# Router shift products and two rotary turns one tile later, small turns between the products of larger tiles

## The diff under test

In the plan of PSUM tiles the turns `rT` of (qa, 0, 3) and (qr, 0, 3) come one projection tile later, `shift 0` comes behind `attn_o (1, 2)`, and `shift 1` behind `attn_o (1, 3)`. The 16 turns of `b1` are made in four parts between the blocks of `ret_o (0, 2)`, ahead of blocks 1, 3, 5 and 7, and the 8 products of `shT` in four parts in the same way in `attn_o (0, 3)`. The banks of the tiles behind follow from the new order.

```diff
--- before.py
+++ after.py
@@ -121,7 +121,7 @@
             for t in TILES_OF[kind]:
                 slots.append((kind, c, t))
                 if kind in ("qa", "ka", "qr", "kr"):
-                    wait = 3 if (kind, c, t) in (("qa", 0, 3), ("qr", 0, 2)) else 2
+                    wait = {("qa", 0, 3): 4, ("qr", 0, 2): 3, ("qr", 0, 3): 3}.get((kind, c, t), 2)
                     after.setdefault(s + wait, []).append((("rT", kind, c, t), "act"))
                 s += 1
 
@@ -156,9 +156,9 @@
         plan += sorted(after.get(n, []), key=lambda x: order.get(x[0][0], 4))
     plan += [(("b1", 0), "act")]
     plan += [(("ret_o", c, t), "dve") for c in range(2) for t in (2, 3)]
-    plan += [(("attn_o", 0, 2), "dve"), (("shT",), "act"), (("attn_o", 0, 3), "dve"), (("shift", 0), "dve")]
-    plan += [(("attn_o", 1, 2), "dve"), (("shift", 1), "dve"), (("yT", 0, 0), "dve"), (("yT", 1, 0), "dve")]
-    plan += [(("attn_o", 1, 3), "dve"), (("yT", 0, 1), "dve"), (("ada", 4), "act"), (("ada", 5), "act")]
+    plan += [(("attn_o", 0, 2), "dve"), (("shT",), "act"), (("attn_o", 0, 3), "dve")]
+    plan += [(("attn_o", 1, 2), "dve"), (("shift", 0), "dve"), (("yT", 0, 0), "dve"), (("yT", 1, 0), "dve")]
+    plan += [(("attn_o", 1, 3), "dve"), (("shift", 1), "dve"), (("yT", 0, 1), "dve"), (("ada", 4), "act"), (("ada", 5), "act")]
     plan += [(("yT", 1, 1), "dve"), (("out", 0, 2), "dve"), (("out", 0, 3), "dve")]
     plan += [(("uT", 0, 0), "act"), (("uT", 1, 0), "act"), (("out", 1, 2), "dve")]
     plan += [(("uT", 0, 1), "act"), (("logits", 0), "dve"), (("rank", 0), "dve"), (("out", 1, 3), "dve")]
@@ -169,6 +169,9 @@
 
 BETWEEN = {("out", 1, 2): {4: [("uT", 0, 0), ("uT", 1, 0)]},
            ("out", 1, 3): {4: [("uT", 0, 1)], 5: [("logits", 0)], 7: [("rank", 0)]}}
+
+SMALL = {("ret_o", 0, 2): {k: [("b1", k // 2)] for k in (1, 3, 5, 7)},
+         ("attn_o", 0, 3): {k: [("shT", k // 2)] for k in (1, 3, 5, 7)}}
 
 PLAN = psum_plan()
 OPEN = [("proj", "qa", 0, 2), ("proj", "qa", 0, 3), ("proj", "qr", 0, 2), ("proj", "qr", 0, 3)]
@@ -1515,9 +1518,30 @@
                     last = three(ps, hi[:, k0 + k, cols], lo[:, k0 + k, cols], n, k, start and k == 0, stop and k == KB - 1)
                 return last
 
+            def small_tile(name, q):
+
+                ps = bank_of(name)
+                if name[0] == "b1":
+                    if q == 0:
+                        pe.wait_ge(in_b1, 16)
+                    pairs = b1_rows[:].rearrange("e (h c q s) -> e h c q s", h=2, c=OUT_BLOCKS, s=4)
+                    for n in range(4 * q, 4 * q + 4):
+                        h, kk = divmod(n, KB)
+                        last = pe.transpose(ps[:, n * E:(n + 1) * E], pairs[:, h, kk // 4, :, kk % 4], ident[0:E, 0:E])
+                else:
+                    if q == 0:
+                        pe.wait_ge(gates_summed, KB)
+                    for k in range(2 * q, 2 * q + 2):
+                        last = pe.matmul(ps[:, k:k + 1], sums[0][:, D:][:, feature(k)], ones[:, 0:1],
+                                         start=True, stop=True)
+                if q == 3:
+                    last.then_inc(psum_full, 1)
+
             def router_tile(name):
 
-                if name[0] == "uT":
+                if name[0] in ("b1", "shT"):
+                    small_tile((name[0],) if name[0] == "shT" else ("b1", 0), name[1])
+                elif name[0] == "uT":
                     _, t, j = name
                     pe.wait_ge(u_ready, 2 * j + t + 1)
                     tile(name, lambda ps: turn(ps, [u2[:, t, feature(4 * j + k)] for k in range(4)]))
@@ -1691,10 +1715,8 @@
                     was_read(pe, ("ro", h, 1))
                     tile(name, lambda ps: turn(ps, [g[:, t, (2 * b + j) * P:(2 * b + j + 1) * P]
                                                     for j in range(2) for t in range(2)]))
-                elif kind == "b1":
-                    pe.wait_ge(in_b1, 16)
-                    pairs = b1_rows[:].rearrange("e (h c q s) -> e h c q s", h=2, c=OUT_BLOCKS, s=4)
-                    tile(name, lambda ps: turn(ps, [pairs[:, h, kk // 4, :, kk % 4] for h in range(2) for kk in range(KB)]))
+                elif kind in ("b1", "shT"):
+                    start_tile(name)
                 elif kind == "ret_o":
                     _, col, t = name
                     if t == 3:
@@ -1708,7 +1730,8 @@
                             def emit(ps):
                                 return product(ps, oH, oL, CHUNK_OF[("ret_o", 2 * col + kh)], cols, k0=KB * kh,
                                                start=kh == 0, stop=kh == 1,
-                                               blocks_of=(oL_ready, 0, 4) if (col, t_) == (0, 2) else None)
+                                               blocks_of=(oL_ready, 0, 4) if (col, t_) == (0, 2) else None,
+                                               between=SMALL.get(nm, {}) if kh == 0 else {})
                             if kh == 0:
                                 last = tile(nm, emit, signal=False)
                                 if t_ == 3:
@@ -1718,20 +1741,12 @@
                 elif kind == "attn_o":
                     _, c_, t = name
                     tile(name, lambda ps: product(ps, aH, aL, CHUNK_OF[("attn_o", c_)], slice((t - 2) * P, (t - 1) * P),
-                                                  blocks_of=(oL_ready, 4, 4) if (c_, t) == (0, 2) else None))
+                                                  blocks_of=(oL_ready, 4, 4) if (c_, t) == (0, 2) else None,
+                                                  between=SMALL.get(name, {})))
                 elif kind == "yT":
                     _, t, j = name
                     pe.wait_ge(y_ready, 2 * j + t + 1)
                     tile(name, lambda ps: turn(ps, [gate_r[:, t, (4 * j + k) * P:(4 * j + k + 1) * P] for k in range(4)]))
-                elif kind == "shT":
-                    pe.wait_ge(gates_summed, KB)
-
-                    def emit(ps):
-                        for k in range(KB):
-                            last = pe.matmul(ps[:, k:k + 1], sums[0][:, D:][:, feature(k)], ones[:, 0:1],
-                                             start=True, stop=True)
-                        return last
-                    tile(name, emit)
                 elif name == ("shift", 0):
                     was_read(pe, ("shT",))
                     pe.wait_ge(in_late, 64)
```

## What the kernel has to compute

```python
def reference(x, c, ctx, ...):
    mod = silu(c) @ w_ada + b_ada
    sh1, sc1, g1, sh2, sc2, g2 = jnp.split(mod[:, None, :], 6, axis=-1)
    h = modulate(x, norm1, sh1, sc1)
    qr, kr, vr, gr, qa, ka, va, gate_r, gate_a = split_in_proj(h @ w_in)
    ...
    q_r = apply_rope(split_heads(qr, RET_HEADS), *rope_ret)
    q_a = apply_rope(rms_norm(split_heads(qa, ATTN_HEADS), attn_q_norm), *rope_attn)
    ...
    y = sigmoid(gate_r) * (ret_branch @ w_ret_o) + sigmoid(gate_a) * (attn_branch @ w_attn_o)
    x = x + g1 * (y @ w_out)
    t = modulate(x, norm2, sh2, sc2)
    logits = t @ w_router + b_router          # top 4 of 32 experts by token
    # each expert: a = t @ w1[e] + b1[e]; clamped SwiGLU; @ w2[e] + b2[e]; weighted sum
    return x + g2 * expert_sum
```

## Baseline

| what | before |
|---|---|
| median of 3 runs | 1462.93 us (1456.36 to 1466.04) |
| profiled execution, its own time | 1456.37 us |
| span of the profiled execution | 1454.6 us |
| TensorE matmul busy | 1377.3 us (95%) |
| VectorE busy | 513.9 us (35%) |
| ScalarE busy | 326.5 us (22%) |
| weight products L1501, L1502, L1503 (x416 each) | 171.2, 162.0 and 162.4 us |
| expert products L1821 and L1839 | 465.6 and 230.3 us |
| chain that ended last, by engine | PE 67%, DMA 28%, DVE 2% |
| moved by DMA | 491.88 MB, mean 338 GB/s |

### Profiler output for the unedited kernel

One profiled execution on the slowest core, in us unless ns is written; L12 is line 12 of the kernel. 1 busy time (PEld: TensorE's weight loads), 2 busy tenths in 40 slices (PEclk: granted clock), 3 DMA queues, 4 the chain that ended last, 5 costly groups with the idle time before them and its releaser, 6 DMA issues.

```text
span 1454.6 us, 16699 instructions
## 1 busy us (share of the span) xinstructions
PE 1377.3 (95%) x6378; PEld 729.0 (50%) x6378; DVE 513.9 (35%) x979; ACT 326.5 (22%) x535; POOL 62.4 (4%) x43
## 2 busy tenths in 40 slices
PE   6899999999999999999999999989899898989997
PEld 4687677878788764334343434333343342423332
DVE  3755545545577733222213112221221222112212
ACT  4745755424553322001010101001010010100000
POOL 0230033003000000000000000000000000000000
PEclk9999999999999999999999999999999999999999
DMA  9813312244678899999999999999999999999996
GB/s 355 317 59 116 116 58 95 80 167 151 223 269 301 332 371 403 412 429 426 429 428 429 428 429 428 428 428 428 429 428 428 428 429 428 428 429 428 427 428 279
DMA packets 67181, 491.88 MB, mean 338 GB/s; under 512 B 6048, under 2 KB 6688, under 8 KB 40224
## 3 DMA queue, kind: packets, MB, share of 16 engines
q1 hardware_dynamic: 67136, 491.27, 82.0%
HBM read 490.21 MB, written 1.05 MB: 338 GB/s over the span
## 4 chain that ended last, share of the span: by engine, by line
PE 67%; DMA 28%; DVE 2%; issue 1%; ACT 1%; SPq 1%; DVEq 0%; ACTq 0%
PE bank L1821 18%; DMA wx<-in_w_exp_in 16%; DMA wx<-in_w_exp_out 11%; PE bank L1839 9%; PE bank L1501 8%; PE bank L1503 8%; PE bank L1502 8%; PE bank L1798 3%; PE bank L1868 3%; PE bank L1686 2%; PE bank L1588 2%; PE bank L1850 1%; PE bank L1662 1%; PE bank L1674 1%; PE bank L1649 1%
## 5 line engine op out<-in xcount | busy, mean ns | idle before, releaser
L1821 PE MATMUL bank<-wx,xg 128*64 128x512 f32 x2048 | 465.6, 598 | 29.2 <-DMA wx<-in_w_exp_in 27.1
L1821 PEld LDWEIGHTS bank<-wx,xg 128*64 128x64 f32 x2048 | 141.7, 137 | 315.2 <-issue 291.6
L1839 PE MATMUL bank<-wx,act_t 128*64 128x512 f32 x992 | 230.3, 599 | 15.5 <-DMA wx<-in_w_exp_out 15.3
L1501 PE MATMUL bank<-wh,hH 128*128 128x512 f32 x416 | 171.2, 411 | 0.9 <-DVE hL L1041 0.9
L1503 PE MATMUL bank<-wh,hL 128*128 128x512 f32 x416 | 162.4, 390 | 0.0
L1502 PE MATMUL bank<-wl,hH 128*128 128x512 f32 x416 | 162.0, 389 | 0.0
L931 ACT ACTIVATE a_sb<-bank 128x512 f32<-128x512 f32 x32 | 19.1, 598 | 609.7 <-PE bank L1821 609.7
L1839 PEld LDWEIGHTS bank<-wx,act_t 128*64 128x64 f32 x992 | 67.7, 136 | 139.9 <-issue 135.4
L963 DVE TENSOR_TENSOR wl<-raw,wh 128x2048 fp32r<-128x2048 f32 x54 | 122.0, 2294 | 39.0 <-ACT wh L685 39.0
L1419 DVE COPY a_sb<-bank 128x512 f32<-128x512 f32 x32 | 22.1, 692 | 249.7 <-PE bank L1821 249.7
L685 ACT ACTIVATE wh<-raw 128x2048 fp32r<-128x2048 f32 x54 | 100.7, 1907 | 38.8 <-PE bank L1503 32.0
(11 more groups left out here) (242 smaller groups left out, 1171.9 us busy)
## 6 DMA issues: line engine op xcount, KB each, us to landing
wx<-in_w_exp_in SPq DMA_DIRECT2D x128, 2048.0 KB, 37.2
wx<-in_w_exp_out SPq DMA_DIRECT2D x62, 2048.0 KB, 37.2
raw<-in_w_in SPq DMA_DIRECT2D x38, 1024.0 KB, 7.4
raw<-in_w_ada SPq DMA_DIRECT2D x16, 1024.0 KB, 4.9
raw<-in_w_ada SPq DMA_DIRECT2D x16, 512.0 KB, 11.9
raw<-in_w_ret_o SPq DMA_DIRECT2D x8, 1024.0 KB, 9.0
raw<-in_w_attn_o SPq DMA_DIRECT2D x4, 1024.0 KB, 8.9
raw<-in_w_out SPq DMA_DIRECT2D x4, 1024.0 KB, 7.6
```

Source lines behind the costliest of these rows:

```text
L1501: pe.matmul(ps[:], hi, wh[wslot][:, kk, :], start=start, stop=False)
L1821: last = pe.matmul(banks[4 + c][half * HALF:(half + 1) * HALF, :], xg[:, k, place_in_trio(u), :], wx[slot_of(m)][:, at_:at_ + CW], start=k ...
L1839: last = pe.matmul(banks[6][half * HALF:(half + 1) * HALF, :], acts[:, 4 * c + s, :], wx[slot_of(m)][:, s * D + half * CW:s * D + (half + ...
```

## Forecast, written ahead of the run

TensorE was taken to set the pace where the change acts, DMA the end. Gains of 2.8 + 1.5 + 2.0 - 1.1 = 5.2 us, two thirds (3.5 us) passing, gave 1459.5 us, range 1453 to 1466 us.

## On the chip

The edit hardly moved the run time (-0.27%).

The kernel after takes 1452.85 us in the median of 22 runs (1450.51 to 1455.45). The kernel before, run beside it, takes 1456.61 us in the median of 22 runs (1452.11 to 1466.04), where its first three runs, which are among them, had given 1462.93 us. The ratio is 0.9973, with a 95% interval of 0.9965 to 0.9982: 3.8 us faster. The profiled execution after took 1452.39 us with a span of 1450.6 us, against 1454.6 us. TensorE was busy for 1376.6 us (before 1377.3 us), and the chain is 68% PE and 28% DMA (before 67% and 28%).

The account below looks back on a forecast made before the run.

Parts of the forecast that it names:

- the time to start from: Whole kernel: the 1462.93 us median of three runs before, from which the forecast took 3.5 us.
- The bias turns: 16 small expert-bias turns, spread through ret_o (0, 2): about 2.0 us gained on TensorE, about 1.1 us given back.
- The wait for the split of o: At ret_o: split's first quarter ends about 419.1 us, TensorE is free at 418.0; gives about 1.1 us back.
- The fall of the clock: Behind the bias turns: granted clock 0.66 over 5 us, 16 matmuls instead of 24, about 2 us lost; spreading avoids it.
- The rotary turns: Turn of qa tile 3: its 2.81 us wait for VectorE's rotary product goes one projection tile later, gaining 2.8 us.
- The shift products: Ahead of the first shift product: the 1.53 us wait goes with attn_o(1, 2) between, gaining 1.5 us.
- Two thirds pass to the end: From TensorE's 5.2 us gain to the kernel's end: some is met again at later waits, leaving 3.5 us.
- The reading that DMA sets the end: Behind TensorE's early stretch: DMA engines at 429 GB/s from 650 us on set the end.
- The rival of a slower kernel: At ret_o(0, 2): late bias tile delays VectorE's split to about 432 us; with clock falling, about 1466 us; no separate chance.

## Afterwards

### Why the prediction was wrong

**The main cause of the gain.** The change moves two rotary turns one projection tile later, so TensorE no longer stands idle for 2.81 us before the first of them. With that part alone the kernel took 1451.55 us against 1457.49 us (ratio 0.9967, interval 0.9955 to 0.998), and the trace shows the stretch with the turns 3.16 us shorter. The whole change brought, as far as these intervals tell, no more than that part alone (1456.61 to 1452.85 us, ratio 0.9973, interval 0.9965 to 0.9982): the rest of it is a gain of 1.62 us at the shift products and a loss of 0.92 us at the bias turns, by the profiles. The 5.9 us of that part alone are more than the trace shows for the wait. Part of the rest is, as far as the runs tell, that the clock falls less often: the mean granted clock of an execution is 0.998 in the median with the turns moved and 0.996 in the kernel before.

**The step that failed for the range: the time to start from.** The prediction said 1459.5 us, with a range of 1453 to 1466 us, and 1452.85 us was measured, 0.15 us below it. The prediction took 3.5 us off 1462.93 us, the median of three runs from 1456.36 to 1466.04 us. Over 22 runs the kernel before has a median of 1456.61 us. The forecast difference of 3.4 us was close to the measured 3.8 us; taken from 1456.61 us it would have given about 1453 us. The rows had a sign of it: the profiled execution took 1456.37 us, 6.6 us below the median of three. The low end of the range was drawn without asking how uncertain three runs leave the start. What makes a run of this kernel slow or fast is for the most part the clock: in 40 further runs of the kernel before, 1453.55 us stands beside a mean granted clock of 1.000 and 1464.36 us beside 0.990, and between them the time grows by about 1.05 us for each 0.001 (a line through the 40 runs, correlation -0.92).

**The size of the difference was right by luck: two errors cancelled.** The prediction summed 5.2 us on TensorE and let two thirds pass to the end. TensorE gained 3.85 us in the profile by the stretches that the change touches (3.15 - 0.92 + 1.62), and all of it passed.

- *The bias turns, forecast as a gain of 2.0 - 1.1 = 0.9 us.* This term had the wrong sign. In the profiles compared, the stretch from the `ada` products to the end of `attn_o (0, 2)` grew from 54.54 to 55.46 us. The wait for the split of o was foreseen at 1.1 us and came at 1.27 us. What was left out is the price of the parts. As one block the 16 turns take 2.03 us. In four parts between large products they take 4 x 0.82 = 3.3 us, with the changeovers: from the start of one part to the start of the next it is 2.18 us, of which six products at 0.227 us are 1.36 us. The fall of the clock was put at 2.0 us, though the row read for it, 16 products instead of 24 over 5 us, gives 1.7 us; two profiles with and two without it, otherwise equal in this stretch, put it at 1.6 us. It was also counted as if it came each time. With the turns as one block the stretch took 54.5 us in two profiles, where the clock fell, and 52.9 us in two others, where it did not; with the four parts it took 55.5 us in both profiles. So the spread costs 0.9 us against an execution with the fall and 2.5 us against one without; of the 2.5 us the wait is about half and the parts are the other half. The kernel before with only the bias turns spread took 1460.37 us against 1457.76 us (ratio 1.0021, interval 1.0007 to 1.0035), and the changed kernel with the turns in one block again took 1449.69 us against 1457.49 us (ratio 0.9945, interval 0.9928 to 0.9962, four runs), better than the full change.
- *The rotary turns, forecast at 2.8 us.* Right in mechanism and near in size: the wait is gone and the stretch is 3.15 us shorter. It is worth more than that on average, as the 2.8 us wait is in some executions followed by about 3 us at half the clock. Two of the four profiles that still had the wait show it, with 1.5 us lost between there and the `ada` products. The kernel before's own profile happened to be one of the others.
- *The shift products, forecast at 1.5 us.* Right: 1.62 us, and 1.71 us in the trace with this part alone, whose time does not tell a gain from none (1454.77 us against 1457.49 us, interval 0.9967 to 1.0002). The wait of 1.53 us went, and the spread of the `shT` products added nothing.
- *Two thirds pass to the end.* Wrong: all passes. The first expert product came 4.12 us earlier and the span was 4.0 us shorter. With 24 products more on TensorE ahead of `ret_o` the two moved by 21.5 and 21.6 us, and the time by the 20.3 us that these products take. From the first expert product to the end it was 922.7 to 923.2 us in seven of the eight profiles. The reading that DMA sets the end was right, but TensorE decides when its stream is full: each buffer is loaded again only when TensorE has used it, so the stream runs just as much earlier. Its last transfer was issued at 1401.76 us before and at 1397.57 us after, 4.19 us earlier.

**The rival of a slower kernel.** The prediction named a way to 1466 us: a bias tile that is full late delays ScalarE's next rounding and so VectorE's next split, until TensorE waits for it at about 430 us. This is in the trace up to the last step: ScalarE did evict the bias tile late, at 423.98 us, and VectorE's split started only at 426.48 us. Its first half was done at about 428.7 us. TensorE needed it at about 430.1 us (an estimate: 415.89 us and two tiles of 24 products at 0.227 us, with the four parts of 0.82 us), and its timeline shows no wait there; the four parts themselves had held TensorE back.

What stays open is how often the clock falls in each place: eight profiles show seven falls ahead of the experts, in five places, each behind a wait or a run of small turns, and seven of the eight show one more in the first expert, behind a wait of 1.51 us. Why the full change and its variant with the bias turns in one block differ by 3.2 us in their medians, where the profiles show at most the 2.5 us above, is open too; the variant has only four runs.

### What to carry to other kernels

Small work spread between large products is not free, even where its operands have long been there: count the parts, and put a wait out of the way by order, which had no cost that these profiles show, before splitting work. Where a stage that is limited by transfers frees its buffers by use, time taken out ahead of it can pass to the end in full, as it did here. With three runs that are 0.7% apart, look at the granted clock of each, forecast the difference and take the width of the range from the spread of the start as well.

### What the runs showed of the hardware

**A fall of the granted clock is not a property of the code alone.** Behind the same wait of 2.8 us for the rotary product the products ran at 0.43 us each for some 3 us in two profiles, and at 0.23 us in two others; behind the block of 16 small turns it was two and two, leaving aside the run with 24 products behind it. These are the two levels, 1.2 and 2.4 GHz. One such fall costs 1.5 to 1.6 us here. It came behind waits as short as 1.38 us, and behind the small turns with no wait at all. A longer one, with a granted clock of 0.71 from 20 to 25 us and of 0.61 from 25 to 30 us, stands in one profile, where the wait ahead was 2.34 us. The Trainium skill, "TensorE: Matmul & The Clock Gate", section "What's actually happening", says that the same kernel can differ from run to run in how many of its matmuls are slow, depending on where its start falls; the profiles agree in that equal instructions had two outcomes, while what the start has to do with it no run here shows. The section "Wait — 56ns, not 53.3ns?" gives 426.7 ns from start to start at the low level and 215.7 ns at the high one for 512 columns; here it is 0.43 us and 0.227 us, so the slow figure agrees and the fast one is 5% longer in these rounded-half products.

**Going from a product to small turns and back has a price.** Four float32 turns of 32 columns add 0.82 us between the rounded-half products (2.18 us from part to part, with six products of 0.227 us), eight add 1.31 us (4.03 us, with twelve). That is 0.12 us for each turn and about 0.33 us for each changeover (an estimate from these two). Two one-column float32 products of `shT`, which stand in the records as four, add 0.49 us (1.85 us from part to part, with six products), a quarter of the 1.9 us that all eight take in one block.
